# Moving the second layer's modulation projection into a later loop, and giving the squares of a norm one dependency each

### Which function is being tuned?

```python
def ada_modulation(cond, w_ada, b_ada):          # cond (B, 1024), w_ada (1024, 6144)
    m = jax.nn.silu(cond) @ w_ada + b_ada
    return jnp.split(m[:, None, :], N_ADA, axis=-1)

def modulate(x, norm_w, shift, scale):
    return rms_norm(x, norm_w) * (1 + scale) + shift

for i in range(DEPTH):                           # DEPTH = 2
    sh1_p, sc1_p, g1_p, sh2_p, sc2_p, g2_p = ada_modulation(c_ctx[None, :], ada_w[i], ada_b[i])
    sh1_s, sc1_s, g1_s, sh2_s, sc2_s, g2_s = ada_modulation(c, ada_w[i], ada_b[i])
    hp, hs = modulate(xp, norm_mix[i], sh1_p, sc1_p), modulate(xs, norm_mix[i], sh1_s, sc1_s)
    ...                                          # layer 0: pooling + latent attention; layer 1: neighbourhood attention
    xp = xp + g1_p * mp
    xs = xs + g1_s * ms
    xp = xp + g2_p * channel_mixer(modulate(xp, norm_mlp[i], sh2_p, sc2_p), mlp1[i], mlp2[i])
    xs = xs + g2_s * channel_mixer(modulate(xs, norm_mlp[i], sh2_s, sc2_s), mlp1[i], mlp2[i])
```

### What was edited?

The ada pieces become a function. Layer 0's 12 pieces run at the start as before; layer 1's 12 pieces are recorded one or two at a time at the end of each of the 8 passes of the key/value loop, and their biases and gains are added after the loop. The scratch of the ada projection stays allocated until then. The slot that holds the key/value weights is left out of the rotation during the loop. Apart from that, every buffer of squares used by a norm gets 8 dependencies, one for each chunk; so do the squares of the query projection.

```diff
+        pinned = set()
         def wload(dram_ap, shape_str=None, parts=128, **kw):
+            while (slot_rr[0] % NSLOT) in pinned:
+                slot_rr[0] += 1
+            wload.last = slot_rr[0] % NSLOT
             s = slots[slot_rr[0] % NSLOT]
...
             for c in range(8):
-                X("scalar", "activation", rxl, [sq.r], out=sqv[:, c, :], in_=xsrc[:, c, :], func=AF.Square)
-                X("tensor", "matmul", [sq.r, RC], [RB[b]], PB[b][:, 0:n], lhsT=ones_b, rhs=sqv[:, c, :],
+                X("scalar", "activation", rxl, [sq.res[c % len(sq.res)]], out=sqv[:, c, :], in_=xsrc[:, c, :], func=AF.Square)
+                X("tensor", "matmul", [sq.res[c % len(sq.res)], RC], [RB[b]], PB[b][:, 0:n], lhsT=ones_b, rhs=sqv[:, c, :],
                   start=(c == 0), stop=(c == 7))
...
+        def ada_piece(l, pc):
+            tbk = 6 + l
+            wv, wr = wload(d_wada[l][:, pc * 512:(pc + 1) * 512].rearrange("(c p) n -> p c n", p=128))
+            b = nb("ada", [0, 1, 2, 3])
+            for kc in range(8):
+                X("tensor", "matmul", [cs_b.r, wr], [RB[b]], PB[b][0:2, :], lhsT=csb[:, kc, :], rhs=wv[:, kc, :],
+                  start=(kc == 0), stop=(kc == 7))
+            mr = mrow[pc % 2]
+            X("vector", "tensor_copy", [RB[b]], [mr.r], out=mr.ap[0:2, :], in_=PB[b][0:2, :])
+            for j in range(4):
+                jj = pc * 4 + j
+                X("tensor", "matmul", [mr.r, RC], [RB[tbk]], PB[tbk][:, jj * 2:jj * 2 + 2],
+                  lhsT=mr.ap[0:2, j * 128:(j + 1) * 128], rhs=ident_f[0:2, 0:2], start=True, stop=True)
...
+        ada_deferred = (mini is None) and stage >= 3
+        if mini is None:
+            for pc in range(12):
+                ada_piece(0, pc)
+            ada_finish(0)
...
-            sq = A.alloc("sq_m", 2048)
+            sq = A.alloc("sq_m", 2048, nres=8)
...
-        sq_b = A.alloc("sq", 2048)
+        sq_b = A.alloc("sq", 2048, nres=8)
...
         wkv_v, wkv_r = wload(d_win0_kv.rearrange("(c p) n -> p c n", p=128))
+        pinned.add(wload.last)
...
                 kv_block(hv_, hb_.r, kb, rope_tile=rt.ap, r_rope=rt.r)
+                if ada_deferred:
+                    for pc in range((kb * 12) // 8, ((kb + 1) * 12) // 8):
+                        ada_piece(1, pc)
...
             A.free(sq_b, rstd_b)
+            if ada_deferred:
+                ada_finish(1)
+                A.free(cs_b, bada_b, *mrow)
+            pinned.clear()
...
-            sq_b = A.alloc("sq1", 2048)
+            sq_b = A.alloc("sq1", 2048, nres=8)
```

More of the change, by code:

```diff
@@ L421, in build_program, with ada_finish @@
             X("vector", "memset", [], [RM], mods_b.ap, 0.5)
-        for l in range(2):
-            if mini is not None:
-                break
+        def ada_piece(l, pc):
             tbk = 6 + l
[L426 to L439, removed]
+            wv, wr = wload(d_wada[l][:, pc * 512:(pc + 1) * 512].rearrange("(c p) n -> p c n", p=128))
[9 more added lines that the diff above has]
+                  lhsT=mr.ap[0:2, j * 128:(j + 1) * 128], rhs=ident_f[0:2, 0:2], start=True, stop=True)
+        def ada_finish(l):
+            tbk = 6 + l
             for k in range(2):
@@ L443, in build_program @@
                   op=ALU.add)
-        A.free(cs_b, bada_b, *mrow)
-        for l in range(2):
             for k in range(2):
@@ L450, in build_program @@
                   scalar=1.0, in1=V_NMLP[l], op0=ALU.add, op1=ALU.mult)
+        ada_deferred = (mini is None) and stage >= 3
[3 more added lines that the diff above has]
+            ada_finish(0)
+            if not ada_deferred:
+                for pc in range(12):
+                    ada_piece(1, pc)
+                ada_finish(1)
+        if not ada_deferred:
+            A.free(cs_b, bada_b, *mrow)
         def MOD(l, kind, cond):
@@ L717, in build_program @@
                           rhs=hT[:, c, blk(tb)], start=(c == 0), stop=(c == 7))
-                    X("scalar", "activation", [RB[bq[j]]], [sq_b.r], out=sq2[:, j, :], in_=PB[bq[j]], func=AF.Square)
+                    X("scalar", "activation", [RB[bq[j]]], [sq_b.res[j]], out=sq2[:, j, :], in_=PB[bq[j]], func=AF.Square)
                 bs = nb("qs", [4, 5])
                 for j in range(2):
-                    X("tensor", "matmul", [sq_b.r, RC], [RB[bs]], PB[bs], lhsT=ones_b, rhs=sq2[:, j, :], start=(j == 0), stop=(j == 1))
+                    X("tensor", "matmul", [sq_b.res[j], RC], [RB[bs]], PB[bs], lhsT=ones_b, rhs=sq2[:, j, :], start=(j == 0), stop=(j == 1))
                 rstd_from(PB[bs], rstd_b.ap, 1.0 / 256, slice(0, 128), RB[bs], rstd_b.r)
```

### What does the profiler show before the change?

The page is one execution under the profiler, slowest core; times in us unless marked ns, Lnnn a source line. Parts: engine busy times, 40 slices in busy tenths (PEclk is TensorE's granted clock), DMA queues, the critical chain, the costliest instruction groups (busy, mean ns, idle before and its releaser), DMA issues.

```text
span 3587.1 us, 36826 instructions; the slowest of 8 cores (3575.1 to 3587.1 us)
## 1 busy us (share of the span) xinstructions
PE 2399.4 (67%) x9739; PEld 968.0 (27%) x9921; DVE 1615.6 (45%) x2231; ACT 1523.1 (42%) x2656; POOL 94.4 (3%) x132
## 2 busy tenths in 40 slices
PE   5732465445777767677389999346666666649997
PEld 2320132111222212222034444112222222214444
DVE  0123743233444354443446657344545454346665
ACT  0024034445778847787341121435354545441111
POOL 1100000000000000000000000000000000000000
PEclk7565776667889988898689999678888888769998
DMA  9930111200000000001002120021121211302331
GB/s 145 158 121 0 15 55 52 73 30 19 5 5 5 5 1 5 5 16 24 12 12 48 24 48 13 1 39 35 27 34 18 35 26 25 54 12 36 51 56 71
DMA packets 98295, 127.16 MB, mean 35 GB/s; under 512 B 13520, under 2 KB 74704, under 8 KB 98096
## 3 DMA queue, kind: packets, MB, share of 16 engines
q0 software_dynamic: 73680, 74.88, 14.4%
q1 hardware_dynamic: 24416, 49.91, 4.3%
HBM read 188.83 MB, written 10.81 MB: 56 GB/s over the span
## 4 chain that ended last, share of the span: by engine, by line
PE 51%; DVE 17%; ACT 14%; issue 8%; DMA 7%; DVEq 1%; ACTq 0%; another core or an unknown queue 0%; SPq 0%; POOL 0%; POOLq 0%
PE psum L291 51%; DVE arena L291 17%; ACT arena L291 14%; DMA arena<-w_ada 3%; DMA arena<-rbt 2%; DMA arena<-xw 1%; DVEq L137 1%; ACTq L137 0%; DMA arena<-xp 0%; DMA arena<-xb 0%; DMA arena<-w_in 0%; DMA ys<-arena 0%; DMA yp<-arena 0%; DMA arena<-cache_kropeT 0%
## 5 line engine op out<-in xcount | busy, mean ns | idle before, releaser
L291 PE MATMUL psum<-arena 128*128 128x512 bf16 (+8 forms) x9739 | 2399.4, 387 | 1178.7 <-ACT arena L291 632.3
L291 PEld LDWEIGHTS psum<-arena 128*128 128x128 bf16 (+4 forms) x9921 | 968.0, 110 | 2609.8 <-issue 1997.4
L291 ACT ACTIVATE arena<-psum 128x512 bf16<-128x512 f32 (+9 forms) x1698 | 913.9, 583 | 1099.0 <-PE psum L291 1040.7
L291 DVE SCALAR_TENSOR_TENSOR arena<-psum,arena 128x512 f32<-128x512 f32 (+4 forms) x954 | 711.3, 750 | 746.7 <-ACT arena L291 634.8
L291 DVE TENSOR_TENSOR arena<-arena 128x512 bf16<-128x512 f32 (+13 forms) x626 | 411.7, 661 | 399.7 <-ACT arena L291 360.1
L291 ACT ACTIVATE arena<-arena 128x512 bf16<-128x512 f32 (+6 forms) x655 | 430.4, 659 | 366.6 <-PE psum L291 176.2
L291 DVE SCALAR_TENSOR_TENSOR arena<-arena 128x512 f32<-128x512 f32 (+4 forms) x212 | 150.9, 722 | 341.1 <-ACT arena L291 333.5
L291 DVE COPY arena<-psum 128x512 f32<-128x512 f32 (+5 forms) x157 | 94.0, 603 | 346.8 <-PE psum L291 311.0
L291 ACT ACTIVATE arena<-psum,arena 96x512 f32<-96x512 f32 (+2 forms) x205 | 140.3, 685 | 157.0 <-PE psum L291 152.6
L291 ACT COPY arena<-psum 128x512 f32<-128x512 f32 (+1 forms) x64 | 36.3, 567 | 336.5 <-PE psum L291 233.3
L291 DVE RECIPROCAL arena<-psum 64x512 f32<-64x512 f32 x32 | 107.6, 3361 | 2.7 <-PE psum L291 1.8
(11 more groups left out here) (17 smaller groups left out, 16.9 us busy)
## 6 DMA issues: line engine op xcount, KB each, us to landing
arena<-w_mlp POOLq DMA_DIRECT2D x32, 1024.0 KB, 9.2
arena<-w_ada POOLq DMA_DIRECT2D x24, 1024.0 KB, 22.2
arena<-xb SPq DMA_DIRECT2D x8, 2048.0 KB, 7.8
arena<-rbt SPq DMA_DIRECT2D x32, 240.0 KB, 3.6
arena<-xw SPq DMA_DIRECT2D x3, 2048.0 KB, 8.0
arena<-w_in POOLq DMA_DIRECT2D x8, 768.0 KB, 9.4
ys<-arena SPq DMA_DIRECT2D x2, 2048.0 KB, 6.9
arena<-w_out POOLq DMA_DIRECT2D x6, 512.0 KB, 7.2
```

Of the source, the lines that this page charges most:

```text
L291: return getattr(e, meth)(*a, **kw)
```

### What were the times without the change?

| | before |
|---|---|
| measured time | 3591.79 us |
| the profiled execution's own time | 3588.63 us |
| its span on the slowest core (core 6) | 3587.1 us |
| TensorE matmul busy (PE) | 2399.4 us, 67% |
| VectorE busy (DVE) | 1615.6 us, 45% |
| ScalarE busy (ACT) | 1523.1 us, 42% |
| the chain that ended last | PE 51%, DVE 17%, ACT 14%, issue 8%, DMA 7% |
| loads of ada weights | 24, 1024 KB each, 22.2 us median from issue to landing |
| mean granted TensorE clock of core 6 | 0.818 of full speed |

### Faster or slower?

New time over old: 0.9434, so faster.

The changed kernel takes 3388.39 us (median of 11 runs) against 3592.15 us for the kernel before (median of 10): ratio 0.9434, 95% interval 0.9391 to 0.9476. It is 204 us faster, where 125 us had been forecast, and 42 us under the lower end of the range (3430 us).

What follows compares the result with a forecast made beforehand. It took no changed stage as bound by TensorE's own work: DMA bounds the start, a serial chain each key/value pass, and squares wait for matmuls in norms. 3592 - 88 + 76 - 113 = 3467 us; predicted 3465, range 3430 to 3500.

Steps and rivals of the forecast that it cites:

- A norm saves 4.8 us, 113 us in all: In 23 exposed norms of 512 tokens, seven gaps between squares shrink from 1.46 to 0.77 us; about 110 us less, some 3 in the short one.
- A deferred piece costs 6.34 us, 76 us in all: In the key/value loop, each of 12 moved ada pieces delays the next pass's transposes by 6.34 us, about 76 us added.
- The start saves 88 us: At the start, 12 ada pieces instead of 24 let the transposes begin near 105 instead of 193 us, about 88 us less.
- The reading that the DMA bounds it: At the start, the DMA bounds: weight transfers for 24 ada pieces run from 6.91 to 170.76 us.
- Fresh memory for the x tile: At the start, the first x tile, no longer on freed ada scratch, is already there; its 14.76 us wait goes, within the 88.
- The way to slower: In the key/value loop, every deferred piece waits 22 us for its weights: 266 us on top, 3733 us; chance of slower 0.01.

### Why was the prediction right in direction and wrong in size?

The main cause of the 204 us is the split of the squares (a dependency for each of the 8 chunks that a norm squares): with it alone the kernel took 3426.2 us, 166.7 us less than before. With the deferral alone (layer 1's 12 ada pieces moved into the key/value loop) it took 3548.05 us, 44.8 us less. The two gains add up to 211.5 us, 8 more than both together gave: they work nearly independently. The forecast of 3467 us was 3592 - 88 (start) + 76 (pieces in the loop) - 113 (norms); the last two terms were mis-sized, both so that the kernel came out faster than forecast.

- **A norm saves 4.8 us, 113 us in all: too small.** The mechanism was right: each square waited for the matmul on the one ahead, 1.46 us apart, and the norms are exposed. The step that failed is the pace of the freed squares. The forecast had 7 gaps a norm shrink from 1.46 to 0.77 us, the pace of "ScalarE's independent operations". But 0.77 was half of a row of two other operations (with a bias, 1.54 us together; one takes 0.72 us). These were not independent: the next such row began 1.80 us later (529.95 to 531.75), after a wait that VectorE ended:

```profile
531.75 1.54 ACT L291 ACTIVATE arena<-arena 128x512 bf16<-128x512 f32 x2 [0.26 <-DVE arena L291]
```

Eight freed squares take 4.27 us, and one takes 0.63, so they start (4.27 - 0.63) / 7 = 0.52 us apart, and 7 x (1.46 - 0.52) = 6.6 us. In layer 1 a norm went from 20.63 us (2297.30 to 2317.93) to 14.06 us (2124.38 to 2138.44): 6.57 us, 151 us for 23. ScalarE's timeline of one such norm, before and then after, from one point of it to the same point of the next:

```profile
2297.30 0.63 ACT L291 ACTIVATE arena<-arena 128x512 bf16<-128x512 f32 x1 [0.82 <-PE psum L291]
...
2317.93 0.63 ACT L291 ACTIVATE arena<-arena 128x512 bf16<-128x512 f32 x1 [0.82 <-PE psum L291]
```

```profile
2124.38 0.69 ACT L291 ACTIVATE arena<-psum,arena 128x512 f32<-128x512 f32 x1 [0.82 <-PE psum L291]
...
2138.44 0.69 ACT L291 ACTIVATE arena<-psum,arena 128x512 f32<-128x512 f32 x1 [0.82 <-PE psum L291]
```

With the squares split alone 167 us were measured. On core 6 they lie where the norms are: 31.1 us ahead of the key/value loop (5 norms, one of them short), 54.9 us in the loop (8), 56.8 us from the first MLP to layer 1's norms (8), and 25.7 us after that (3). The 16 us beyond 151 were not taken apart; the short norm, squares that now run ahead of TensorE's turn, and the higher mean clock of the key/value loop (0.74 against 0.65) are candidates.

The Trainium skill, "ScalarE: Activation LUTs", What ACT_TABLE_LOAD costs, says that back-to-back activations overlap by about 93 ns; the trace agrees roughly, 0.63 - 0.52 = 0.11 us.

- **A deferred piece costs 6.34 us, 76 us in all: too large.** That a piece delays the next pass was right. The step that failed is the price: it was read at the start, from a stretch in which TensorE ran at a granted clock of 0.50, and carried to the loop without a look at the clock there. In the loop the piece follows the projection's matmuls, at a granted clock of 1.00, and the next one comes 3.8 us later. The changed kernel without the 12 pieces took 3343.35 us, 45.0 us less, 3.75 us a piece; on core 6 its loop was 39.9 us shorter, and with the deferral alone the loop grew by 42.8 us.

- **The start saves 88 us: right.** It went from 239.8 to 153.9 us, 85.9 us less; two other kernels with 12 pieces at the start took 159.4 and 159.9 us, so 80 to 86 us. The reading that the DMA bounds it holds as well. Fresh memory for the x tile, which the prediction put into the same term, is worth almost nothing by itself: with both projections at the start and only that buffer moved, the kernel took 3588.87 us, and 0.8 us was left at the issue of the prefix's load. The wait moved to later tiles and the weights. What the placement is worth with only 12 pieces at the start, no run shows.

- **The way to slower (each piece in the loop waits 22 us for its weights) did not happen.** For the ten weight loads issued in the loop (the first two had been issued ahead of it), the trace of the changed kernel has nobody waiting, and 9.3 us median to landing:

```profile
L298 POOL DMA_DIRECT2D arena<-w_ada x10: 876/876/876, 383.2 to 607.1; - x10
...
who waited for it (us, times):
...
DMA to landing us min/median/max: 8.1/9.3/15.2
```

In sum: the norms gave 54 us more than forecast (167 for 113) and the pieces cost 31 us less (45 for 76). With the measured terms the sum is 3592 - 86 + 45 - 167 = 3384 us, 4 us from the 3388 measured, which is as near as these terms are known (the start 80 to 86, the pieces 40 to 45 us).

### What carries over to other kernels?

Where a producer writes chunks of one buffer that another engine consumes in turn, give each chunk its own dependency: one dependency for the whole buffer turned a stream of 0.52 us into a ping-pong of 1.46 us. When work is moved, price it at its new place, at the clock granted there: here it went from 6.34 us at 0.50 to 3.78 us at 1.00, from one piece to the next. A pace read from a row must come from an operation that nothing else paced; look at what ended the idle time before it.

### What was not expected of the hardware?

TensorE stayed at a granted clock of 0.50 for 19.01 us (122.45 to 141.46 of the kernel before) although its matmuls were busy for 16.01 us of them; these are the ada matmuls with two output rows, and the tiny ones. In the loop, the same matmuls kept 1.00 over 7.55 us (5.68 busy) once the projection, with 128 and 96 output rows, had run ahead of them. But the projection is not needed for it: at the start of the changed kernel, where only ada matmuls had run, they were granted 1.00 from 74.18 to 79.40 us (3.94 of 5.22 busy), after 0.50 from 69.61 to 73.20 us (3.57 of 3.59 busy). So neither the two output rows nor the matmuls that ran ahead settle the level by themselves; what does, these runs do not show.
